# The last head's gate chain moved ahead of the next chunk, and one load of recurrence weights moved back

**Profile.** One profiled execution on the slowest core, in us unless ns is written; L12 is line 12 of the kernel. 1 busy time (PEld: TensorE's weight loads), 2 busy tenths in 40 slices (PEclk: granted clock), 3 DMA queues, 4 the chain that ended last, 5 costly groups with the idle time before them and its releaser, 6 DMA issues.

```text
span 1129.0 us, 11057 instructions; the slowest of 8 cores (1110.6 to 1129.0 us)
## 1 busy us (share of the span) xinstructions
PE 1017.5 (90%) x4312; PEld 597.9 (53%) x4312; DVE 806.1 (71%) x848; ACT 590.9 (52%) x542; POOL 3.8 (0%) x15
## 2 busy tenths in 40 slices
PE   4659689999999678999999989999899999988998
PEld 1216367777777335675555545554455445543453
DVE  2455388898889858977778877796558565766563
ACT  2131445656555678666666566674335443553441
POOL 0000000000000000000000000000000000000000
PEclk9659699999999789868888999999888878898887
DMA  9999999999999997989999999999999999999993
GB/s 295 343 339 339 343 335 286 335 337 337 338 334 338 338 340 245 310 310 327 343 339 334 340 343 336 327 325 337 346 341 345 343 343 336 347 340 345 342 344 122
DMA packets 37296, 369.37 MB, mean 327 GB/s; under 512 B 4060, under 2 KB 6012, under 8 KB 7420
## 3 DMA queue, kind: packets, MB, share of 16 engines
q1 hardware_dynamic: 36956, 368.40, 96.3%
q10 hardware_dynamic: 288, 0.26, 0.1%
HBM read 368.12 MB, written 0.52 MB: 327 GB/s over the span
## 4 chain that ended last, share of the span: by engine, by line
PE 42%; DMA 8%; DVE 8%; ACT 4%; issue 1%; DVEq 0%; ACTq 0%; SPq 0%
PE ps L594 13%; PE ps L596 12%; PE ps L595 12%; DMA raw<-w_ua 6%; DVE w_lo L1164 6%; ACT w_hi L866 3%; PE ps L743 3%; DMA raw<-w_ul 1%; DMA raw<-w_pa 1%; PE ps L762 1%; PE ps L759 0%; DVE lo_f L1352 0%; PE ps L602 0%; PE ps L601 0%; DVE tap L1317 0%
## 5 line engine op out<-in xcount | busy, mean ns | idle before, releaser
L1164 DVE TENSOR_TENSOR w_lo<-raw,w_hi 128x2048 fp32r<-128x2048 f32 (+1 forms) x209 | 464.4, 2247 | 110.9 <-ACT w_hi L866 109.8
L866 ACT ACTIVATE w_hi<-raw 128x2048 fp32r<-128x2048 f32 (+1 forms) x209 | 385.7, 1875 | 232.4 <-DMA raw<-w_ua 74.5
L596 PE MATMUL ps<-w_lo,h_hi 128*67 128x512 f32 (+2 forms) x704 | 298.1, 423 | 0.0
L595 PE MATMUL ps<-w_hi,h_hi 128*67 128x512 f32 (+2 forms) x704 | 297.7, 423 | 0.0
L594 PE MATMUL ps<-w_hi,h_hi 128*67 128x512 f32 (+1 forms) x480 | 203.9, 425 | 32.5 <-DVE w_lo L1164 32.4
L1178 DVE SCALAR_TENSOR_TENSOR acc<-raw,cact,acc 128x1024 f32<-128x1024 f32 x92 | 118.1, 1284 | 57.8 <-DMA raw<-ada_w 56.0
L596 PEld LDWEIGHTS ps<-w_lo,h_hi 128*67 128x67 f32 (+2 forms) x704 | 106.2, 151 | 73.2 <-issue 5.8
L595 PEld LDWEIGHTS ps<-w_hi,h_hi 128*67 128x67 f32 (+2 forms) x704 | 106.8, 152 | 67.5 <-issue 5.2
L594 PEld LDWEIGHTS ps<-w_hi,h_hi 128*67 128x67 f32 (+1 forms) x480 | 71.8, 150 | 92.5 <-DVE w_lo L1164 46.8
L594 PE MATMUL ps<-w_hi,h_lo 128*66 128x512 f32 (+1 forms) x224 | 97.2, 434 | 17.3 <-DVE w_lo L1164 17.3
L600 PE MATMUL ps<-h_hi,w_lo 128*128 128x512 f32 x256 | 103.8, 405 | 7.7 <-DVE h_lo L1157 4.8
(11 more groups left out here) (166 smaller groups left out, 799.1 us busy)
## 6 DMA issues: line engine op xcount, KB each, us to landing
raw<-ada_w SPq DMA_DIRECT2D x96, 1024.0 KB, 19.8
raw<-w_ua SPq DMA_DIRECT2D x22, 2048.0 KB, 12.4
raw<-w_ul SPq DMA_DIRECT2D x22, 2048.0 KB, 14.7
raw<-w_dn SPq DMA_DIRECT2D x21, 2048.0 KB, 12.7
raw<-w_x SPq DMA_DIRECT2D x16, 1024.0 KB, 17.8
raw<-w_gb SPq DMA_DIRECT2D x8, 2048.0 KB, 10.7
raw<-w_ga SPq DMA_DIRECT2D x8, 2048.0 KB, 11.4
raw<-w_pa SPq DMA_DIRECT2D x8, 2048.0 KB, 11.0
```

The lines of the kernel that those rows point to most:

```text
L595: pe.matmul(out, a_hi, b_hi, start=False, stop=False)
L596: return pe.matmul(out, a_hi, b_lo, start=False, stop=stop)
L866: act.activation(hi, full, ACT.Copy).then_inc(hi_made, 1)
L1164: v.tensor_tensor(lo, full, hi.bitcast(F32), ALU.subtract).then_inc(lo_made, 1)
```

**Timings so far.**

| what | value |
|---|---|
| time, 2 runs: median (lowest to highest) | 1139.63 us (1126.45 to 1152.81) |
| profiled execution: time; span of the slowest core | 1130.77 us; 1129.0 us |
| spans of the eight cores | 1110.6 to 1129.0 us |
| PE, DVE, ACT busy, share of the span | 90%, 71%, 52% |
| moved by DMA | 369.37 MB, mean 327 GB/s |
| main queue, share of 16 engines | 96.3% |
| chain that ended last | PE 42%, DMA 8%, DVE 8%, ACT 4% |

**Computes.**

```python
h = rms_norm(x, norm_mix_g[l]) * (1.0 + sc1) + sh1       # sc1, sh1, ...: blocks of silu(c) @ ada_w + ada_b
z = h @ w_in[l] + b_in[l]
x_rnn, g_rnn, x_pool, g_br = jnp.split(z, ...)
xr = causal_dwconv(x_rnn, conv_w[l], conv_b[l])
# rg_lru, 8 heads of 256 channels:
r = sigmoid(einsum(xr, wa) + ba); i = sigmoid(einsum(xr, wx) + bx)
log_a = 8 * r * log_sigmoid(lam); a = exp(log_a)
inp = sqrt(-expm1(2 * log_a)) * (i * xr)
h_t = a_t * h_(t-1) + inp_t                              # scan over 512 positions
ya = h_t * gelu(g_rnn)
yb = multiscale_pool(x_pool, ...)
merged = gate_a * (ya @ proj_a) + gate_b * (yb @ proj_b)
x = x + gt1 * (merged @ w_out)
# then the gated MLP with a causal convolution, and a final RMSNorm
```

**Change tried.** In the second period (h = 1) the recurrence weights come behind both x units in the stream, and so in the order of requests and of splits. On ScalarE the last head's `keep_rec` and `lru_decay` (two pairs of sigmoids, a pair of tanh and a pair of exp) stand directly behind the splits of ("gr", 0), ahead of those of ("gr", 1); the square comes one unit earlier. On VectorE the last head's `lru_input` stands ahead of the low parts of ("gr", 1), and `lru_var` one unit before its old place.

```diff
@@ def period_keys(h):
     if h == HEADS - 1:
         return gr[1:2] + [("g", h, 0)] + gr[2:]
+    if h == 1:
+        return [("x", h + 1, 1), ("x", h + 2, 0), ("g", h, 0)]
     return [("x", h + 1, 1), ("g", h, 0), gr[0] if h == HEADS - 2 else ("x", h + 2, 0)]
@@ ScalarE
             high(keys[3])
+            keep_rec(HEADS - 2)
+            lru_decay(HEADS - 1)
             for c in range(1, len(CH)):
...
                     if c == 1 and k == 1:
-                        keep_rec(HEADS - 2)
                         keep_sums(len(BLOCKS) - 1)
                         rows_out(before)
-                        lru_decay(HEADS - 1)
-                    if c == 1 and k == 3:
+                    if c == 1 and k == 2:
                         lru_square(HEADS - 1)
@@ VectorE
             weight_low(keys[3])
+            lru_input(HEADS - 1)
             for c in range(1, len(CH)):
...
                     if c == 1 and k == 2:
-                        lru_input(HEADS - 1)
                         modulation(len(BLOCKS) - 1)
-                    if c == 2 and k == 0:
+                    if c == 1 and k == 3:
                         lru_var(HEADS - 1)
```

**Effect.** The edit cost 1.8% of the run time.

The changed kernel took 1148.3 us in the median of 11 runs (1136.92 to 1159.09), the kernel before 1141.75 us in the median of 10 (1120.24 to 1168.64). The ratio is 1.0182, with a 95% interval of 1.0122 to 1.0243: slower by 1.2 to 2.4%, so that whether it is over 2% stays unclear. Forecast were 1124 us, in a range of 1113 to 1142 us, and a gain of 4 us. The profiled execution took 1144.1 us and has a span of 1142.3 us, again on core 6.

A forecast was written before the change was run, and what follows sets the result against it. The prediction took the weight stream as the bound. Gains of 2 us (second period, net) and 3 us (last head), of which 4 reach the end, led from about 1128 to 1124 us, range 1113 to 1142.

The forecast's parts named there:

- a gain of 4 us: Whole kernel: of 2 us from the second period and 3 us from the last head, 4 expected to reach the end.
- the gap of 165 to 180 us: Second period: transfers ran at 241 GB/s, share 0.80, while the queue waited for the recurrence weights' buffer.
- the 3 us of transfer time: Second period: the x unit asked for first and two blocks behind it fill 20% of 15 us, about 3 us.
- the weight stream as the bound everywhere: Whole kernel: streams 369 MB at a 96% mean transfer share, so the weight stream bounds it.
- slack: Second period: ScalarE splits the x unit ahead of the square and xr_hi; some microseconds of slack, 1 us given back.
- move the third split 3 to 5 us earlier: Last head: gate chain fills ScalarE's 3.84 us wait; transfers standing still from 420 to 430 follow about 3 us earlier.
- about 1128 us: Starting time of the kernel before, from the lower two of its runs at 1126.45, 1130.77 and 1152.81 us.
- the way to a slower kernel: Around 404 to 411 us: TensorE idle 7 us, longer at 1.2 GHz, ending at 1165 us; over 2% slower had chance 0.03.

**Why the prediction was wrong.**

The main cause of the slower kernel is a wait that asks for one unit more than it needs. Finished units are counted by one semaphore, by their place in the stream. The change put the recurrence weights of head 1 behind x unit (3, 0), the first half of the input products of head 3, in the stream, while TensorE still does the gates of head 1 first. ScalarE's gate chain of head 1 and the request of the queue of transfers for the weights of head 2 therefore both waited for x unit (3, 0). On the slowest core the queue asked for nothing from 201 to 231 us, the slice from 200 to 228 us moved at 74 GB/s where it had been 335, and the request came 56.4 us behind the one before instead of 32.8 (50.0 instead of 32.7 us on a core at full clock in both kernels).

With the whole change kept and only the numbers set right, the kernel took 1138.22 us beside 1142.99 us of the kernel before (ratio 0.994), and the first request behind the heads, for the gelu chunk ("gr", 1), came at 392.2 instead of 404.5 us (medians of eight cores), 12.3 us earlier. With one of the two waits then made late again, ScalarE's or the queue's, the kernel took 1147.2 and 1147.89 us beside 1143.22 us (1.0058 and 1.0056). With both waits made late in the kernel before and nothing else changed, that first request came 12.6 us late (401.1 for 388.5 us); the time, 1152.86 beside 1142.99 us or 1.0045 with an interval of 0.9977 to 1.0112, neither confirms nor excludes a loss.

Point by point:

- Asked for first, the x unit was to fill the gap of 165 to 180 us, and the prediction counted the 3 us of transfer time as gained. The gap was filled (share 0.80 to 0.99), and its worth was wrong: this half of the change alone took 1157.59 us beside 1142.99 us, ratio 1.012. This is the step that failed. The request moved, but the prediction put at nothing what its new place in the stream does to the waits that are numbered by it: 12.3 us at the first request behind the heads.
- Even counted right, the 3 us are not there. With the right numbers the first request behind the heads came at 392.2 us, with the old order and only the last head's gate chain moved at 389.2 us. The prediction took the weight stream as the bound everywhere; in these periods TensorE sets the pace. The windows (PE, PEld, DVE, ACT, POOL busy, PE clock, DMA share, GB/s) and the queue's timeline of the kernel before, core 6:

```profile
195.00:210.00 15.00, 15.00 (x73) 10.04 (x72) 11.09 (x13) 8.59 (x12) 0.00 (x0) 1.00 0.98 338
210.00:240.00 30.00, 30.00 (x146) 21.64 (x145) 26.69 (x27) 17.39 (x20) 0.00 (x0) 1.00 1.00 337
```

```profile
171.20 0.33 SPq L526 DMA_DIRECT2D raw<-w_lru  x1
...
203.96 0.33 SPq L526 DMA_DIRECT2D raw<-w_lru  x1
...
236.68 0.33 SPq L526 DMA_DIRECT2D raw<-w_lru  x1
```

  TensorE is busy in all of these 45 us at a granted 1.00, 2.4 GHz, and the requests that its gates release follow 32.76 and 32.72 us apart. At 337 GB/s the transfers are as full, which is why their mean share of 96% looked like the bound; these rows alone do not tell which of the two paces. The same core in the kernel with only the last head's gate chain moved, where its granted clock was lower, does:

```profile
172.00:210.00 38.00, 38.00 (x161) 27.89 (x164) 30.46 (x31) 19.66 (x22) 0.00 (x0) 0.81 0.87 290
```

  With the same stream the requests now follow 37.85 us apart (172.07 and 209.92), TensorE is still busy throughout, and the share of the transfers has fallen to 0.87: the interval went with TensorE's clock. A hole in the transfers that no engine has to wait for was worth nothing here.
- ScalarE splits that unit ahead of xr_hi, the rounded input of the gates; the prediction took this as slack and gave back 1 us. The size was probably off. In the changed kernel the split had to wait 5.73 us for its buffer, xr_hi stood behind it, VectorE stood 9.66 us for xr_hi on the slowest core, and TensorE 2.42 us for the modulation behind that. The first request behind the heads is 3.0 us later (392.2 for 389.2 us), in one execution of each and at different granted clocks; the times, 1138.22 and 1138.4 us, don't show it.
- The last head's gate chain, put in the place of the 3.84 us in which ScalarE waited for weights, was to move the third split 3 to 5 us earlier, of which about 3 us were counted. The mechanism held, and the term came out somewhat larger. From the first request of the chunk ("gr", 1) to the last one behind the chain it is 67.6 us before and 62.4 us after, and with the chain moved alone the kernel took 1138.4 us beside 1142.99 us, ratio 0.9949, some 5.8 us with an interval of 1 to 11.
- The forecast time stood on about 1128 us for the kernel before, from the lower of its runs. Over ten runs its median is 1141.75 us, and by the medians 14 of the 24 us between 1124 and 1148.3 us lie in this starting point; the mean of its four lowest runs is 1125.3 us, and by these the starting point was right and the whole difference lies in the change.
- As the way to a slower kernel the prediction named TensorE, left without work around the chain and granted 1.2 GHz for longer. It is not that way. TensorE worked 4.83 of 10 us there (430 to 440 us, slowest core) and the mean granted clock of the next 10 us was 0.66; in the kernel before it worked 4.48 of 10 us (410 to 420) and the next 10 us had 0.82. So the clock was lower for longer, as that way has it, and the stretch became 5 us shorter all the same.

The Trainium skill, "Perfetto Trace Analysis", section "Optimization Strategy", says to find, within the regime of interest, the gaps on the engine that one optimizes for, and which semaphore they wait for. The kernel before agrees with the first half: in the periods TensorE has no gap (30.00 of 30 us), so the gap of the transfers was no gap of the engine that sets the pace. In the changed kernel the second half leads to the cause: on the slowest core TensorE stands 8.20 us for a modulation of VectorE, VectorE's product ahead of it stood 13.4 us for ScalarE's sigmoids, and these stood 11.70 us for `unit_done`.

The size of the loss stays open. The two halves alone, 1.012 and 0.9949, multiply to 1.007, one late wait alone gave 1.006, and the whole change was measured at 1.0182, against other runs of the kernel before. The 1.0182 is 1145.8 us over 1125.3 us, and 1125.3 is the mean of the four lowest of the ten runs of the kernel before (1120.24 to 1130.34); of the 50 runs of the kernel before beside the later experiments none took less than 1132 us. So a good part of the 1.8% may lie in these four runs; no run measured the whole change beside the halves. In the profiled executions the changed kernel is 11.5 us late at the second request of ("gr", 3) and 15.4 us late at the end (medians of eight cores, 455.8 to 467.3 and 1117.5 to 1132.9 us). So about 4 us come later, where the change touches nothing. Cores 0 to 3 have a mean granted clock of 0.893 to 0.906 over the execution against 0.933 to 0.938 before, and of 0.84 to 0.85 against 0.94 to 0.95 from 960 to 1100 us. Whether the change causes that, or these executions only differ in it, no run settles.

**What to carry to other kernels.**

Where finished work is counted by one semaphore, a number stands for a place in the producer's order. Whoever reorders requests must compare each consumer's number with the order in which the producer works, for every wait that uses it, and not only those on the moved transfer; a number too high costs time (here 12.3 us at the end of the heads), a number too low can let a buffer be overwritten that is still read, and no single engine's program shows either. And before a gap in the transfers is priced, look at the engine that paces the stretch: in this kernel requests came at a steady interval with that engine busy throughout, and filling the gap gained nothing, while taking 3.84 and 1.74 us of waiting out of ScalarE's way to the splits gained 5 us at the next requests.

**What was not expected of the hardware.**

TensorE's granted clock stayed low for a stretch of work behind a pause. Windows of the changed kernel, core 0, where TensorE has no work from 226.6 to 234.1 us (columns: PE, PEld, DVE, ACT, POOL busy, PE clock, DMA share, GB/s):

```profile
226.00:228.00 2.00, 0.65 (x3) 0.19 (x2) 0.64 (x1) 1.99 (x4) 0.00 (x0) 1.00 1.07 401
...
230.00:232.00 2.00, 0.00 (x0) 0.00 (x0) 1.59 (x2) 0.38 (x1) 0.00 (x0) 0.50 0.97 283
...
238.00:240.00 2.00, 2.00 (x7) 1.56 (x6) 1.97 (x2) 0.76 (x1) 0.00 (x0) 0.52 0.99 356
240.00:242.00 2.00, 2.00 (x10) 1.65 (x9) 2.00 (x2) 0.00 (x0) 0.00 (x0) 1.00 0.99 348
```

It is granted 0.50 (1.2 GHz) from about 230 us on, and 1.00 (2.4 GHz) again from about 240. So some 5.9 us of work behind the pause ran at half speed: the eight sums of one adaLN block took 1.94 us there and 1.06 us at full clock. By an estimate from these rows, a wait of 7.5 us cost about 3 us more in this way (half of the 5.9).

On core 6 the granted clock was 0.81 from 180 to 242 us, in the changed kernel and with the numbers set right alike, and matmuls of 128x512 followed at 0.26 us instead of 0.23. The Trainium skill, "TensorE: Matmul & The Clock Gate", section "Seeing it yourself", tells of a third state of 13/16 of full clock that a current limiter sets for a whole die under load. The level agrees: 13/16 is 0.8125, and the rows have 0.81. The reach does not, and here the measurement decides: in the kernel with only the last head's gate chain moved, from 172 to 205 us, cores 6 and 7 were at 0.81 and cores 4 and 5 of the same die at 1.00, all four with TensorE busy for the whole 33 us.

```profile
172.00:205.00 33.00, 33.00 (x159) 24.12 (x158) 30.09 (x31) 19.98 (x24) 0.00 (x0) 1.00 1.00 328
...
172.00:205.00 33.00, 33.00 (x140) 24.02 (x140) 27.05 (x27) 18.03 (x22) 0.00 (x0) 0.81 0.92 298
```

The first row is core 4, the second core 6. The lower level makes each period of a head longer: in the changed kernel the wait for one unit more left 56.4 us between the two requests on core 6 and 50.0 us on core 0.
